# A hybrid decoder layer on eight cores: one DMA transpose for x1 in place of eight on TensorE, in a reordered step

## Chip, cores and metric

One Trainium2 chip, eight NeuronCores. Each core runs the same program on its own share of the batch: one prompt sequence of 2048 positions and 16 of the 128 sample rows. No core writes to another. The time is the device time of the slowest core in microseconds; lower is better.

## What is computed

One layer over a tile of 128 positions by 1024 channels. Cut to what matters:

```python
h = rms_norm(x, norm_pre)
z = h @ w_in                      # 7 blocks of 512 columns: su, sv, sg, rq, rk, rv, rg
su, sv = gelu(z_su), gelu(z_sv)
a_out = silu(sg) * spatial_gating(su, layer_norm(sv))   # W_s (128x128, causal) per group
q, k = rotary(rq), rotary(rk) * RET_DK ** -0.5
o, s_final = retention(q, k, rv, s0)                    # chunkwise, state per head
b_out = silu(rg) * group_norm(o)
mix = concatenate([a_out, b_out]) @ w_out
x1 = x + rms_norm(mix, norm_post)
y = x1 + sigmoid(x1 @ w_ple_gate) * (p @ w_ple_proj)
```

x1 is needed twice: as it is in the last line, and transposed (channels on the partitions) as the stationary operand of the product with w_ple_gate, in bf16.

## The kernel before, in words

Each core has 17 tiles of 128 positions: 16 of its prompt sequence and, as tile 8 of the order (SPOS), one of its 16 sample rows by 8 positions. The kernel is written by hand, one program per engine, with semaphores between them; the order of calls in each program is the order on that engine. Weights are loaded in fp32, cast to bf16 and stay in SBUF. Tiles 0 to 3 go through a head in which the weights arrive; tile 4 follows. From then on `for p in range(5, LAST)` runs one step per tile (LAST is 16, whose step is written out behind the loop, with a tail). A step works on three tiles at once: p is projected (seven z blocks, rotary, scores, retention state, o), u = p - 1 goes through the spatial gate, the transposes of its mix and the out projection, and w = p - 2 through the gate and PLE product and is stored.

The TensorE program in a step, before (the line numbers are those of the profile): z(q) (L533); gate(w) (L662) into the pair of PSUM banks G0, G1; sgu(u) (L617); ple(w) (L674); z(k); mixtr(u), eight transposes (L625, L627); z(v); out_half(u) 0 (L641) into G0; qktr(p), eight transposes (L541, L543); state(p) (L558); out_half(u) 1 into G1; scores(p) (L550); z(sv); o(p) (L570, L572); z(su), z(rg), z(sg); x1tr(u), eight transposes of 128x128 (L648). The z blocks alternate between two banks, each of eight matmuls of 512 columns. In the steps behind the sample tile up to three `state_sample` (L608) for the 16 sample states stand between the blocks.

mixtr, qktr and x1tr share one PSUM bank, from which ScalarE copies: mixTa (L1008), qkTa (L999) and x1Ta (L1018), which puts the transposed x1 into the tile's buffer A. `gate(w)` waits for x1Ta.

x1 is made on VectorE in three instructions: the out product times rstd2 and gain into BA[0] (L1322), added to X (L1325), and cast to bf16 into the tile's buffer QK (L1327). It waits for rstd2, which GpSimd makes in two instructions (L1621, L1623) of the sum of squares of ScalarE's sq2 (L1014). VectorE's order behind `scores`: sc(p) (L1261), gn(p) (L1283, L1287), x1(u), ln(p) (L1230, L1232), ot(p) (L1300), vx(p) (L1242, L1250; in the sample tile L1242, L1246, L1248, where the second raises svn to the value that v_out waits for). ScalarE switches its table twice a step: before gelu (sva, L960) and before silu (rga, L980).

SP issues all large DMAs in one order. In iteration p: load_xT(p + 1), load_rope(p + 1), load_x(p + 1), load_p(p + 1), each behind a wait that its buffer is free; the sample states' us_load (L357) and us_store (L362); store_y(p - 2) (L348); in iteration 8 also v_out (L443), behind a wait for svn. GpSimd does rot, vh (L1588), the casts of xT and pT, susg, mixb and small statistics.

Of the kernel before, what the change touches and what calls it, by code (L numbers as in the profile page):

```python
# [24 lines left out]
NPOS = NCH + 1  # L25
# [36 lines left out]
for _i, (_n, _c, _s, _e) in enumerate(PIECES):  # L62
# [11 lines left out]
        "xtA sq vb qkTa sva sua rga sga sbf mixTa sq2 x1Ta th castA "  # L74
# [44 lines left out]
def rot_n(p, b):  # L119

    if p < 4:
        return p + 4 * (b == "k")
    return 8 + 2 * (p - 4) + (b == "k")

# [7 lines left out]
def build_program():  # L132
# [29 lines left out]
    with stack:  # L162
# [137 lines left out]
        def sync_program(e):  # L300
# [48 lines left out]

            def us_load(b):  # L350
# [75 lines left out]
            for p in range(5, NPOS):  # L426
                if 5 < p < LAST:
# [3 lines left out]
                    load_p(p + 1)  # L431
                if p == SPOS + 1:
                    for b in range(7):
                        us_load(b)
# [26 lines left out]
        def tensor_program(e):  # L461
# [189 lines left out]
            def gate(p, pair):  # L651
                c = T[p]
                e.wait_ge(sem["x1Ta"], p + 1)
# [163 lines left out]
            for p in range(5, LAST):  # L817
                u, w = p - 1, p - 2
                ups = updates(p)
                if p == 5:  # L820
                    e.wait_ge(sem["th"], 3)
                    z(p, "q")
                    e.wait_ge(sem["yg"], 3)
                else:
                    z(p, "q")
# [4 lines left out]
                z(p, "k")  # L830
# [3 lines left out]
                z(p, "v")  # L834
# [5 lines left out]
                e.wait_ge(sem["yg"], w + 1)  # L840
                if not T[p].sample:
                    state(p)
                if len(ups) > 2:
                    state_sample(ups[2])
                out_half(u, G[1], 1)
                scores(p, G[2])
                z(p, "sv")
# [8 lines left out]
                z(p, "su")  # L856
# [5 lines left out]
                x1tr(u)  # L862

            p, u, w = LAST, LAST - 1, LAST - 2
            z(p, "q")
            gate(w, PAIR_A)
# [3 lines left out]
            z(p, "k")  # L870
            mixtr(u)
            z(p, "v")
# [26 lines left out]
            for n in range(2):  # L899
                e.wait_ge(sem["x1"], p + 1 + n)  # L900
                e.wait_ge(sem["x1Ta"], p + n)
# [4 lines left out]
            for j in range(2):  # L906
# [4 lines left out]
                for k in range(8):  # L911
                    if j == 0 and k % 4 == 0:
                        e.wait_ge(sem["x1Ta"], p + 1 + k // 4)
# [4 lines left out]
        def scalar_program(e):  # L918
# [18 lines left out]
            def sq(p):  # L937
# [3 lines left out]
                if p > 4:  # L941
                    e.wait_ge(sem["x1tr"], p - 3)
                e.activation(out=flat(c.QK), in_=c.X, func=AF.Square, accum_out=c.ssq).then_inc(sem["sq"], 1)
# [61 lines left out]

            def mixTa(p):
# [9 lines left out]
            def x1Ta(p):  # L1016
                e.wait_ge(sem["x1tr"], p + 1)
# [109 lines left out]
            for p in range(5, LAST):  # L1127
                u, w = p - 1, p - 2
                th(w, PAIR_A)
                mixTa(u)  # L1130
                vb(p, zb(p, "v"))
                qkTa(p)
                if not T[p].sample and T[p].t < NCH - 1:
                    sbf(T[p].t)
                sq2(u, PAIR_A)
                sva(p, zb(p, "sv"))
                sua(p, zb(p, "su"))
                sq(p + 1)
                rga(p, zb(p, "rg"))
                sga(p, zb(p, "sg"))  # L1140
                x1Ta(u)
            p, u, w = LAST, LAST - 1, LAST - 2
            th(w, PAIR_A)
            mixTa(u)
            vb(p, zb(p, "v"))
# [22 lines left out]
            for n in range(2):  # L1168
                e.wait_ge(sem["x1tr"], p + 1 + n)
# [8 lines left out]
        def vector_program(e):  # L1178
# [298 lines left out]
            for p in range(5, LAST):  # L1477
                u, w = p - 1, p - 2
                ups = updates(p)
                rab(p, "q", zb(p, "q"))  # L1480
# [373 lines left out]
```

## Time and profile before

| what | value |
|---|---|
| median of 3 runs | 446.9 us (446.4 to 446.96) |
| profiled execution | 446.31 us |
| span of its slowest core (5) | 444.4 us; the other cores 441.9 to 444.4 |
| granted TensorE clock, mean of a core | 0.991 to 0.997 |
| busy share: PE, DVE, ACT, POOL | 92%, 70%, 53%, 51% |
| DMA queue of SP | 64.2 MB, 46.3% of 16 engines' span |

The page gives one execution. Its busy times are sums over the whole span; a stretch of the loop is read in the windows, and an engine's own order in its timeline, where a bracket behind a row is the idle time before it and what ended it. A matmul of 512 columns is shown with 0.38 us, but one starts every 0.216 us: the ends of matmuls are modelled, so distances between starts are used.

### The profile page before, as it was taken

What the parts mean: (1) busy time and instruction counts of PE and PEld (TensorE: products, weight loads), DVE (VectorE), ACT (ScalarE), POOL (GpSimd) and SP (SyncE); (2) the same over time, 40 slices, a digit from 0 to 9 for tenths busy, and PEclk for the clock granted to TensorE, in tenths of its full rate; (3) what the DMA queues carried; (4) which work ended last, traced back from release to release, by engine and by line L of the source; (5) the groups of instructions that cost most, each with busy time, mean ns of one, the idle gap of its engine ahead of it and who ended that gap; (6) DMA issues with size and microseconds to landing.
All of it is one profiled execution on the core that took longest, in us unless ns stands there. A gap on an engine that the chain in (4) does not pass through costs nothing.

```text
span 444.4 us, 8584 instructions; the slowest of 8 cores (441.9 to 444.4 us)
## 1 busy us (share of the span) xinstructions
PE 406.7 (92%) x2528; PEld 204.0 (46%) x2528; DVE 313.2 (70%) x662; ACT 235.4 (53%) x311; POOL 225.4 (51%) x316
## 2 busy tenths in 40 slices
PE   3898896789899999999998999999999999999974
PEld 2443443344444445454554545454545454444531
DVE  1387899866876575757569777777777867566656
ACT  3545874768432655545462736455464737282542
POOL 0745076756433676767527264636354463826520
PEclk9899999899999999999999999999999999999999
DMA  7999988985326625147118636454432514100102
GB/s 205 311 309 319 325 230 232 317 268 184 142 108 201 182 44 171 32 122 140 49 35 274 194 117 189 121 166 132 130 119 64 174 46 148 47 2 14 58 0 95
DMA packets 30508, 66.83 MB, mean 150 GB/s; under 512 B 2944, under 2 KB 10112, under 8 KB 30464
## 3 DMA queue, kind: packets, MB, share of 16 engines
q1 hardware_dynamic: 28160, 64.20, 46.3%
q0 software_dynamic: 2304, 2.10, 3.0%
q8 instruction: 21, 0.34, 0.3%
q14 instruction: 23, 0.19, 0.1%
HBM read 54.75 MB, written 13.63 MB: 154 GB/s over the span
## 4 chain that ended last, share of the span: by engine, by line
PE 67%; DVE 10%; DMA 8%; issue 7%; POOL 5%; ACT 2%; SPq 0%; DVEq 0%; POOLq 0%; ACTq 0%
PE ps_z L533 32%; PE ps_g L662 11%; PE ps_g L641 8%; DMA s_xst<-w_in 3%; DMA s_stage<-w_out 2%; DMA s_x<-x 2%; DVE s_tmp L1224 2%; PE ps_g L674 2%; PE ps_t L648 1%; POOL s_kr L1579 1%; POOL s_vh L1588 1%; PE ps_z L507 1%; DVE s_ba L1332 1%; DMA s_pst<-pT 1%; PE ps_g L608 1%
## 5 line engine op out<-in xcount | busy, mean ns | idle before, releaser
L533 PE MATMUL ps_z<-s_win,s_xt 128*128 128x512 bf16 x672 | 156.8, 379 | 1.2 <-ACT s_ba L1024 0.5
L533 PEld LDWEIGHTS ps_z<-s_win,s_xt 128*128 128x128 bf16 x672 | 62.3, 98 | 73.7 <-issue 7.8
L641 PE MATMUL ps_g<-s_wout,s_xt 128*128 128x512 bf16 x240 | 56.0, 379 | 0.7 <-DVE s_ba L1322 0.7
L662 PE MATMUL ps_g<-s_wgate,s_xt 128*128 128x512 bf16 x224 | 50.6, 379 | 1.1 <-DVE s_ba L1322 1.1
L1024 ACT ACTIVATE s_ba<-ps_g 128x1024 f32<-128x1024 f32 x14 | 14.3, 1023 | 53.3 <-PE ps_g L662 50.4
L1579 POOL TENSOR_TENSOR s_kr<-s_tmp 128x512 bf16<-128x512 f32 x15 | 23.6, 1572 | 29.4 <-DVE s_tmp L1224 29.3
L507 PE MATMUL ps_z<-s_win,s_xt 128*128 128x512 bf16 x128 | 31.8, 394 | 5.4 <-ACT s_tmp L980 2.6
L662 PEld LDWEIGHTS ps_g<-s_wgate,s_xt 128*128 128x128 bf16 x224 | 21.9, 98 | 27.1 <-issue 1.3
L641 PEld LDWEIGHTS ps_g<-s_wout,s_xt 128*128 128x128 bf16 x240 | 22.2, 98 | 26.3 <-issue 1.1
L1008 ACT ACTIVATE s_xt<-ps_t 128x1024 bf16<-128x1024 bf16 x16 | 16.4, 1023 | 29.2 <-PE ps_t L627 29.2
L1594 POOL TENSOR_SCALAR s_stat<-s_stat 128x1 f32<-128x1 f32 x17 | 4.4, 261 | 51.8 <-DVE s_stat L1232 51.8
L1309 DVE TENSOR_TENSOR ps_g<-ps_g,s_cf 128x512 f32<-128x512 f32 x17 | 11.8, 696 | 22.2 <-PE ps_g L617 22.2
L1274 DVE SCALAR_TENSOR_TENSOR s_Sst<-s_Sst,ps_g 128x128 f32<-128x128 f32 x60 | 13.2, 281 | 18.8 <-PE ps_g L558 18.7
L999 ACT ACTIVATE s_qk<-ps_t 128x1024 bf16<-128x1024 bf16 x15 | 15.3, 1019 | 19.8 <-PE ps_t L543 19.8
L1283 DVE BATCH_NORM_STATS2 s_stat<-ps_g 128x6 f32<-128x128 f32 x64 | 14.2, 284 | 15.2 <-PE ps_g L572 15.2
L1300 DVE TENSOR_SCALAR s_tmp<-ps_g,s_stat 128x128 f32<-128x128 f32 x64 | 21.9, 404 | 3.8 <-POOL s_stat L1604 3.2
L1621 POOL TENSOR_SCALAR s_stat<-s_stat 128x1 f32<-128x1 f32 x15 | 4.4, 295 | 36.2 <-ACT s_xt L1014 34.5
L1322 DVE SCALAR_TENSOR_TENSOR s_ba<-ps_g,s_stat,s_gpost 128x1024 f32<-128x1024 f32 x15 | 18.9, 1263 | 4.5 <-POOL s_stat L1623 4.5
L1337 DVE TENSOR_TENSOR s_x<-s_x,s_ba 128x1024 f32<-128x1024 f32 x15 | 21.7, 1448 | 0.4
L1610 POOL TENSOR_TENSOR s_su<-s_su,s_tmp 128x512 f32<-128x512 f32 x17 | 21.4, 1265 | 0.9 <-ACT s_tmp L995 0.9
L960 ACT ACT_TABLE_LOAD x13 | 16.7, 1283 | 9.8 <-PE ps_z L533 9.8
L1579 POOL TENSOR_TENSOR s_qr<-s_tmp 128x512 bf16<-128x512 f32 x15 | 19.2, 1282 | 5.1 <-DVE s_tmp L1224 5.1
(218 smaller groups left out, 840.7 us busy)
## 6 DMA issues: line engine op xcount, KB each, us to landing
s_stage<-w_in SPq DMA_DIRECT2D x17, 512.0 KB, 11.3
s_x<-x SPq DMA_DIRECT2D x16, 512.0 KB, 5.9
yp<-s_x SPq DMA_DIRECT2D x14, 512.0 KB, 3.0
s_xst<-xT SPq DMA_DIRECT2D x13, 512.0 KB, 5.9
s_ba<-w_in SPq DMA_DIRECT2D x7, 512.0 KB, 10.9
s_ba<-w_out SPq DMA_DIRECT2D x6, 512.0 KB, 5.8
s_stage<-st SPq DMA_DIRECT2D x10, 256.0 KB, 4.7
ss_out<-s_stage SPq DMA_DIRECT2D x10, 256.0 KB, 5.9
```

The lines of the kernel that those rows point to most:

```text
L507: m = e.matmul(out=bank, lhsT=T[p].A[:, k, :], rhs=win[:, k, nb * 512:(nb + 1) * 512], start=(k == 0), stop=(k == 7))
L533: m = e.matmul(out=Z[n % 2], lhsT=T[p].A[:, k, :], rhs=win[:, k, nb * 512:(nb + 1) * 512], start=(k == 0), stop=(k == 7))
L641: m = e.matmul(out=bank, lhsT=c.A[:, k, :], rhs=wout[:, k, n * 512:(n + 1) * 512], start=(k == 0), stop=(k == 7))
L662: m = e.matmul(out=pair[:, n * 512:(n + 1) * 512], lhsT=c.A[:, k, :], rhs=wgate[:, k, n * 512:(n + 1) * 512], start=(k == 0), stop=(k == 7))
L960: e.activation(out=c.sv, in_=bank, func=AF.Gelu_apprx_tanh, scale=c.rstd).then_inc(sem["sva"], 1)
L999: e.activation(out=T[p].QK, in_=PTv, func=AF.Copy).then_inc(sem["qkTa"], 1)
L1008: e.activation(out=T[p].A, in_=PTv, func=AF.Copy).then_inc(sem["mixTa"], 1)
L1300: m = e.tensor_scalar(out=c.ot[:, h * 128:(h + 1) * 128], in0=o4[:, h, :], scalar1=c.gmv[h][:, 0:1], scalar2=c.grs[:, h:h + 1], op0=ALU.su ...
L1322: e.scalar_tensor_tensor(out=BA[0][:], in0=pair, scalar=c.rstd2, in1=gpost[:], op0=ALU.mult, op1=ALU.mult).then_inc(sem["bt"], 1)
L1337: e.tensor_tensor(out=c.X, in0=c.X, in1=BA[1][:], op=ALU.add).then_inc(sem["y"], 1)
L1579: e.tensor_tensor(out=c.QR if b == "q" else c.KR, in0=TMP[2 * (n % 2)][:], in1=TMP[2 * (n % 2) + 1][:], op=ALU.add).then_inc(sem["rot"], 1)
L1610: e.tensor_tensor(out=c.SU, in0=c.SU, in1=c.sg, op=ALU.mult).then_inc(sem["susg"], 1)
```

## The change

x1 of tiles 4 to 14 is transposed by one `dma_start_transpose` per tile, issued by SP from buffer QK into buffer A, in place of x1tr's eight transposes on TensorE and x1Ta's copy on ScalarE. Tiles 0 to 3, 15 and 16 keep the old way; `x1_n` counts those. `gate(w)` waits for the DMA's semaphore x1D. sq, which writes its squares into QK as a throwaway output, waits for the transpose that read it.

The step's order changes too. TensorE: z(k) directly behind z(q), ahead of gate; z(v) and z(sv) one place earlier each; state(p) behind scores(p). VectorE: rab(k) behind rab(q); ln and vx ahead of sc, S and x1; gn and ot last. ScalarE: two one-column activations `table` that bring the gelu and the silu table ahead of the operand; sva earlier, sq last. GpSimd: norm(p) between the two rot, lnrs before rstd2, grs last. SP: x1D(p - 2) behind the loads of iteration p and ahead of us_load, us_store and store_y. The last step (16) has z(k) and z(v) moved in the same way, norm(p) between its two rot, and no x1tr of tile 14 before it. Left out of the diff: the semaphores' names, and `x1_n` in the waits of the last two tiles.

```diff
--- before.py
+++ after.py
@@ -121,6 +121,11 @@
     if p < 4:
         return p + 4 * (b == "k")
     return 8 + 2 * (p - 4) + (b == "k")
+
+
+def x1_n(p):
+
+    return p if p < 4 else 4 + p - (NPOS - 2)
 
 
 def updates(p):
@@ -346,6 +351,11 @@
                 e.wait_ge(sem["y"], p + 1)
                 dst = ys if c.sample else yp[c.t * 128:(c.t + 1) * 128, :]
                 e.dma_start(out=dst, in_=c.X).then_inc(d_y[c.s], 16)
+
+            def x1D(p):
+
+                e.wait_ge(sem["x1"], p + 1)
+                e.dma_start_transpose(out=T[p].A, in_=flat(T[p].QK)).then_inc(sem["x1D"], 16)
 
             def us_load(b):
 
@@ -429,6 +439,8 @@
                     load_rope(p + 1)
                     load_x(p + 1)
                     load_p(p + 1)
+                if p > 5:
+                    x1D(p - 2)
                 if p == SPOS + 1:
                     for b in range(7):
                         us_load(b)
@@ -650,7 +662,10 @@
 
             def gate(p, pair):
                 c = T[p]
-                e.wait_ge(sem["x1Ta"], p + 1)
+                if 3 < p < LAST - 1:
+                    e.wait_ge(sem["x1D"], 16 * (p - 3))
+                else:
+                    e.wait_ge(sem["x1Ta"], x1_n(p) + 1)
                 for n in range(2):
                     for k in range(8):
                         if p == 0 and n == 0:
@@ -819,32 +834,32 @@
                 ups = updates(p)
                 if p == 5:
                     e.wait_ge(sem["th"], 3)
-                    z(p, "q")
+                z(p, "q")
+                z(p, "k")
+                if p == 5:
                     e.wait_ge(sem["yg"], 3)
-                else:
-                    z(p, "q")
                 gate(w, PAIR_A)
                 e.wait_ge(sem["ot"], u + 1)
                 sgu(u, G[4])
                 ple(w, PAIR_B)
-                z(p, "k")
+                z(p, "v")
                 mixtr(u)
                 if len(ups) > 0:
                     state_sample(ups[0])
-                z(p, "v")
+                z(p, "sv")
                 if len(ups) > 1:
                     state_sample(ups[1])
                 e.wait_ge(sem["th"], w + 1)
                 out_half(u, G[0], 0)
                 qktr(p)
-                e.wait_ge(sem["yg"], w + 1)
-                if not T[p].sample:
-                    state(p)
                 if len(ups) > 2:
                     state_sample(ups[2])
                 out_half(u, G[1], 1)
+                e.wait_ge(sem["yg"], w + 1)
                 scores(p, G[2])
-                z(p, "sv")
+                if not T[p].sample:
+                    state(p)
+                z(p, "su")
                 if T[p].sample:
                     e.wait_ge(sem["mixa"], u + 1)
                     q_states(0)
@@ -853,23 +868,21 @@
                         e.wait_ge(sem["usd"], ups[-1] + 1)
                     e.wait_ge(sem["mixa"], u + 1)
                     o(p, G[4])
-                z(p, "su")
                 z(p, "rg")
                 if T[p].sample:
                     q_states(1)
                     o_sample(p)
                 z(p, "sg")
-                x1tr(u)
 
             p, u, w = LAST, LAST - 1, LAST - 2
             z(p, "q")
+            z(p, "k")
             gate(w, PAIR_A)
             e.wait_ge(sem["ot"], u + 1)
             sgu(u, G[4])
             ple(w, PAIR_B)
-            z(p, "k")
+            z(p, "v")
             mixtr(u)
-            z(p, "v")
             z(p, "sv")
             e.wait_ge(sem["mixTa"], u + 1)
             qktr(p)
...
...
@@ -938,8 +951,10 @@
 
                 c = T[p]
                 e.wait_ge(d_x[c.s], 16 * (c.use + 1))
-                if p > 4:
+                if 4 < p < 8:
                     e.wait_ge(sem["x1tr"], p - 3)
+                elif p > 7:
+                    e.wait_ge(sem["x1D"], 16 * (p - 7))
                 e.activation(out=flat(c.QK), in_=c.X, func=AF.Square, accum_out=c.ssq).then_inc(sem["sq"], 1)
 
             def xtA(p):
@@ -1003,6 +1018,12 @@
                 e.wait_ge(sem["S"], t + 1)
                 e.activation(out=Sbf[(t + 1) % 2][:], in_=Sst[:], func=AF.Copy).then_inc(sem["sbf"], 1)
 
+            def table(func, n):
+
+                if n > 0:
+                    e.wait_ge(sem["tab"], n)
+                e.activation(out=stat[4][:, 63:64], in_=cfs("ident")[:, 0:1], func=func).then_inc(sem["tab"], 1)
+
             def mixTa(p):
                 e.wait_ge(sem["mixtr"], p + 1)
                 e.activation(out=T[p].A, in_=PTv, func=AF.Copy).then_inc(sem["mixTa"], 1)
@@ -1014,7 +1035,7 @@
                 e.activation(out=flat(c.A), in_=pair, func=AF.Square, accum_out=c.ssq2).then_inc(sem["sq2"], 1)
 
             def x1Ta(p):
-                e.wait_ge(sem["x1tr"], p + 1)
+                e.wait_ge(sem["x1tr"], x1_n(p) + 1)
                 e.activation(out=T[p].A, in_=PTv, func=AF.Copy).then_inc(sem["x1Ta"], 1)
 
             def th(p, pair):
@@ -1127,22 +1148,23 @@
             for p in range(5, LAST):
                 u, w = p - 1, p - 2
                 th(w, PAIR_A)
+                vb(p, zb(p, "v"))
                 mixTa(u)
-                vb(p, zb(p, "v"))
+                table(AF.Gelu_apprx_tanh, 2 * (p - 5))
+                sva(p, zb(p, "sv"))
                 qkTa(p)
+                sq2(u, PAIR_A)
+                sua(p, zb(p, "su"))
+                table(AF.Silu, 2 * (p - 5) + 1)
                 if not T[p].sample and T[p].t < NCH - 1:
                     sbf(T[p].t)
-                sq2(u, PAIR_A)
-                sva(p, zb(p, "sv"))
-                sua(p, zb(p, "su"))
-                sq(p + 1)
                 rga(p, zb(p, "rg"))
                 sga(p, zb(p, "sg"))
-                x1Ta(u)
+                sq(p + 1)
             p, u, w = LAST, LAST - 1, LAST - 2
             th(w, PAIR_A)
+            vb(p, zb(p, "v"))
             mixTa(u)
-            vb(p, zb(p, "v"))
             sva(p, zb(p, "sv"))
             sua(p, zb(p, "su"))
             rga(p, zb(p, "rg"))
...
@@ -1478,44 +1500,39 @@
                 u, w = p - 1, p - 2
                 ups = updates(p)
                 rab(p, "q", zb(p, "q"))
+                rab(p, "k", zb(p, "k"))
                 bias(u, G[4])
                 mixa(u, G[4])
                 if u == SPOS:
                     vm()
                 yg(w, PAIR_B)
-                rab(p, "k", zb(p, "k"))
                 if len(ups) > 0:
                     usd(ups[0])
                 y(w)
                 if len(ups) > 1:
                     usd(ups[1])
-                if not T[p].sample:
-                    S(p)
-                else:
+                ln(p)
+                if T[p].sample:
                     qm()
                 if len(ups) > 2:
                     usd(ups[2])
+                if not T[p].sample:
+                    vx(p)
                 sc(p, G[2])
+                if not T[p].sample:
+                    S(p)
+                x1(u, PAIR_A)
                 if T[p].sample:
-                    x1(u, PAIR_A)
-                    ln(p)
                     vx(p)
-                    gn(p, G[4])
-                else:
-                    gn(p, G[4])
-                    x1(u, PAIR_A)
-                    ln(p)
-                    ot(p, G[4])
-                    vx(p)
-                if T[p].sample:
-                    ot(p, G[4])
+                gn(p, G[4])
+                ot(p, G[4])
             p, u, w = LAST, LAST - 1, LAST - 2
             c = T[p]
             rab(p, "q", zb(p, "q"))
+            rab(p, "k", zb(p, "k"))
             bias(u, G[4])
             mixa(u, G[4])
             yg(w, PAIR_B)
-            rab(p, "k", zb(p, "k"))
             y(w)
             e.wait_ge(sem["qk"], p + 1)
             e.tensor_copy(out=c.QK, in_=PTv).then_inc(sem["qkTa"], 1)
@@ -1705,10 +1722,12 @@
                     susg(u)
                     mixb(u)
                 rot(p, "q")
+                if p > 5:
+                    norm(p)
+                rot(p, "k")
                 xTc(p + 1)
-                rot(p, "k")
+                pT(p + 1)
                 vh(p)
-                pT(p + 1)
 
                 if p == SPOS - 3:
                     for b in range(3):
@@ -1720,6 +1739,7 @@
                     e.wait_ge(d_y[4], 16)
                     for b in range(8, 12):
                         q_state(b)
+                lnrs(p)
                 rstd2(u)
                 if p == SPOS - 3:
                     for b in range(3, 5):
@@ -1734,17 +1754,12 @@
                 if p == SPOS - 1:
                     for b in range(12, 16):
                         q_state(b)
-                if T[p].sample:
-                    lnrs(p)
-                    grs(p)
-                else:
-                    grs(p)
-                    lnrs(p)
-                norm(p + 1)
+                grs(p)
             p, u = LAST, LAST - 1
             susg(u)
             mixb(u)
             rot(p, "q")
+            norm(p)
             rot(p, "k")
             vh(p)
             lnrs(p)
```

## Rows read from the trace of the kernel before

**Rows 1.** The page, part 1: busy time of each engine over the span

```profile
PE 406.7 (92%) x2528; PEld 204.0 (46%) x2528; DVE 313.2 (70%) x662; ACT 235.4 (53%) x311; POOL 225.4 (51%) x316
```

**Rows 2.** Windows, one per step (6, 9, 12): stretch, length, busy time, clock

```profile
161.03:184.36 23.33, 22.87 (x142) 11.37 (x140) 15.35 (x33) 12.65 (x16) 16.18 (x25) 1.00 0.38 97
...
231.83:258.10 26.27, 24.16 (x154) 12.05 (x152) 21.42 (x52) 12.66 (x16) 13.90 (x20) 1.00 0.73 221
...
306.29:330.30 24.01, 23.94 (x153) 12.01 (x152) 18.30 (x45) 12.66 (x16) 11.98 (x18) 1.00 0.47 142
```

**Rows 3.** Timeline of PE, step 6: start, duration, line, [idle before]

```profile
160.87 3.62 PE L662 MATMUL ps_g<-s_wgate,s_stage 128*128 128x512 bf16 x16
...
171.33 0.39 PE L543 MATMUL ps_t<-s_identb,s_kr 128*128 128x128 bf16 x4
172.11 0.38 PE L558 MATMUL ps_g<-s_vh,s_kr 128*128 128x128 bf16 x4 [0.39 <-POOL s_vh L1588]
...
174.06 0.39 PE L550 MATMUL ps_g<-s_qk 128*128 128x128 bf16 x4
...
176.45 5.54 PE L533 MATMUL ps_z<-s_win,s_xt 128*128 128x512 bf16 x24
181.83 0.61 PE L648 MATMUL ps_t<-s_identb,s_qk 128*128 128x128 bf16 x8
182.47 1.89 PE L533 MATMUL ps_z<-s_win,s_xt 128*128 128x512 bf16 x8
```

**Rows 4.** Chain of waits, step 12 (an update step): start, time on it, line

```profile
315.17 0.32 PE ps_g L608 x4
...
322.55 1.73 PE ps_z L533 x8
```

**Rows 5.** Timeline of ACT and POOL, step 6: square, gelu's table, rstd2

```profile
174.31 1.02 ACT L1014 ACTIVATE s_xt<-ps_g 128x1024 bf16<-128x1024 f32 x1
...
176.25 1.28 ACT L960 ACT_TABLE_LOAD   x1 [0.82 <-PE ps_z L533]
...
175.93 0.57 POOL L1623 TENSOR_TENSOR s_stat<-s_stat,s_mhalf 128x1 f32<-128x1 f32 x1
```

**Rows 6.** Timeline of DVE, step 6: x1's first instruction, ln, vx's last

```profile
178.02 1.25 DVE L1322 SCALAR_TENSOR_TENSOR s_ba<-ps_g,s_stat,s_gpost 128x1024 f32<-128x1024 f32 x1
...
181.31 0.69 DVE L1230 BATCH_NORM_STATS2 s_stat<-s_tmp 128x6 f32<-128x512 f32 x1
...
184.27 0.69 DVE L1250 TENSOR_TENSOR s_vx<-s_tmp,s_gln 128x512 bf16<-128x512 f32 x1
```

**Rows 7.** DMA issues of the span: engine, count, size, us to landing

```profile
yp<-s_x SPq DMA_DIRECT2D x2, 256.0 KB, 2.5
...
sp_out<-s_Sst SPq DMA_DIRECT2D x1, 256.0 KB, 3.3
...
s_cf<-cf SPq DMA_DIRECT2D x1, 64.0 KB, 1.8
```

**Rows 8.** End of step 8: timeline of DVE and SP, then DMA issues 229:232

```profile
225.19 0.69 DVE L1327 CAST s_qk<-s_x 128x1024 bf16<-128x1024 f32 x1
...
228.65 0.69 DVE L1246 TENSOR_TENSOR s_tmp<-s_tmp,s_gln 128x512 f32<-128x512 f32 x1
...
229.73 0.34 SPq L443 DMA_DIRECT2D v_out<-s_tmp  x1
...
231.60 0.38 SPq L342 DMA_DIRECT2D s_pst<-pT  x1
...
v_out<-s_tmp SPq DMA_DIRECT2D x1, 256.0 KB, 3.9
...
s_pst<-pT SPq DMA_DIRECT2D x1, 128.0 KB, 6.4
```

**Rows 9.** Timeline of PE, step 9: idle before two of the state_sample

```profile
239.69 0.38 PE L608 MATMUL ps_g<-s_stage 32*128 32x128 bf16 x4 [1.14 <-DVE s_stage L1356]
...
242.81 0.38 PE L608 MATMUL ps_g<-s_stage 32*128 32x128 bf16 x4 [0.91 <-DVE s_su L1366]
```

More of the change, by code:

```diff
@@ L73 @@
         "xt z_q z_k z_v z_sv z_su z_rg z_sg qk sc u o sgu mixtr out x1tr gate ple qp us "
-        "xtA sq vb qkTa sva sua rga sga sbf mixTa sq2 x1Ta th castA "
+        "xtA sq tab vb qkTa sva sua rga sga sbf mixTa sq2 x1Ta x1D th castA "
         "identb xtD rab bns ln svn vx scd S gns gagg ot bias mixa bt xs x1 yg y castD qm vm usd "
@@ L900, in tensor_program @@
                 e.wait_ge(sem["x1"], p + 1 + n)
-                e.wait_ge(sem["x1Ta"], p + n)
+                e.wait_ge(sem["x1Ta"], x1_n(p) + n)
                 for k in range(4 * n, 4 * n + 4):
@@ L912, in tensor_program @@
                     if j == 0 and k % 4 == 0:
-                        e.wait_ge(sem["x1Ta"], p + 1 + k // 4)
+                        e.wait_ge(sem["x1Ta"], x1_n(p) + 1 + k // 4)
                     m = e.matmul(out=[G[2], G[0]][j], lhsT=T[p].A[:, k, :], rhs=wgate[:, k, j * 512:(j + 1) * 512], start=(k == 0), stop=(k == 7))
@@ L1168, in scalar_program @@
             for n in range(2):
-                e.wait_ge(sem["x1tr"], p + 1 + n)
+                e.wait_ge(sem["x1tr"], x1_n(p) + 1 + n)
                 e.activation(out=T[p].A[:, 4 * n:4 * n + 4, :], in_=PTv[:, 4 * n:4 * n + 4, :], func=AF.Copy).then_inc(sem["x1Ta"], 1)
```

## Prediction

> **What bounds the kernel now.** I read the page first: PE is busy for 92% of the span, the next engine for 70% [rows 1]. Then the windows, one per step of the loop over tiles (a step is the stretch from one tile's gate to the next one's). An ordinary step takes 23.3 us with 22.9 us of PE busy, a step that also updates three sample states 24.0 with 23.9, always at the full granted clock [rows 2]. The reader is to see that there is hardly any idle TensorE time inside a step: in the loop the step's length is the sum of TensorE's instructions plus small stalls. Only the step behind the sample tile (231.8 to 258.1) holds 2.1 us of PE idle. So an edit here can pay only by taking instructions off TensorE or by closing a stall, and anything that makes TensorE wait for longer than it saved costs in full.
>
> **The stalls of a step.** TensorE's timeline of step 6 [rows 3]: the last qk transposes start at 171.33 and need 0.22, yet `state` starts at 172.11, held up by GpSimd's `vh`: 0.56 us lost. The 24 matmuls of su, rg and sg occupy 5.38 (176.45 to 181.83) where three blocks of 1.73 [rows 4] make 5.19: 0.19 lost, since rg needs the bank of sv, whose gelu sits behind a 1.28 us table load [rows 5]. The eight transposes of x1 occupy 181.83 to 182.47, 0.64 us.
>
> **What the change takes off TensorE.** x1tr of tiles 4 to 14 goes out of steps 5 to 15: 11 x 0.64 = 7.0 us, all of it on the path, because TensorE has no idle time that it lay in. ScalarE's copy of 1.02 us goes too; ScalarE is busy for 12.7 of 23.3 us [rows 2], so that is worth nothing by itself. `state` now comes behind `scores`, a block and more later, so the 0.56 goes in the steps that have it (5, 6, 7 and 15; the update steps have none). The table loads are drawn forward to stand before the operand is there (two tiny activations per step, of some 0.2 us each on an engine with 10 us idle): the 0.19 goes. The new order costs something too: on VectorE `sc` now stands behind `vx(p)`, which waits for gelu, bn_stats and GpSimd's `lnrs`. I lay the durations of step 6 behind each other in the new order, counted from the step's z(q): TensorE ends z(sv) at 11.9; ScalarE, after mixTa (until 11.7), the table load (1.28) and its tiny activation, ends gelu at 13.9; from ln's start to vx's end it is 3.65 us now, 181.31 to 184.96 [rows 6], GpSimd's part within, so vx ends at 17.5, `sc` (0.7) at 18.2, S (0.9) at 19.1. TensorE comes to `o` at 18.0: about 0.3 us of stall in an ordinary step, none in an update step, where TensorE is 1.0 us later. The ordinary step becomes 23.33 - 0.64 - 0.56 - 0.19 + 0.3 = 22.2 us, the update step 24.0 - 0.64 - 0.19 = 23.15. Over the loop: steps 5, 6, 7, 15: 4 x 1.1; the sample step 0.64; the step after it 0.64; steps 10 to 13 0.9 each; step 14, with one update, 0.95. Sum 10.3 us, if the DMA transposes are never late.
>
> **What the change adds: a wait of `gate` for a DMA.** The loop of dependences is gate(w), ..., out_half(u), sq2, rstd2, x1(u), x1D(u), and gate(u) in the next step. Now gate starts at 160.87 and the second out half ends at 174.06 [rows 3], 13.2 us. Between them the new order has as many z blocks (v and sv for k and v), but not `state` with its 0.22 and its stall: 12.4. From there to x1: ScalarE's square starts at 174.31, 0.25 behind it, and GpSimd has the result at 176.5 [rows 5], 2.4 us behind the out half. VectorE is free of ln, vx, sc and S at 19.1, where the out half ends at 15.9 (3.46 + 12.4): 3.3 us behind it, so it is VectorE that decides. x1 itself is three instructions from 178.02 until ln starts at 181.31, 3.4 us with the end of the cast [rows 6]. Gate to the end of x1: 12.4 + 3.3 + 3.4 = 19.1 us. With L for the time from x1's cast to the start of gate, a step takes max(22.2, 19.1 + L): **3.1 us of L are covered** by the rest of the old step, z(q) and z(k). In an update step three `state_sample` of 0.33 [rows 4] lie in the same stretch of TensorE, VectorE is then ready only 2.5 behind the out half, and it is max(23.15, 19.35 + L): 3.8 us covered. Gates of steps 6, 7, 8, 15 and 16 have the first window, those of 10 to 14 the second.
>
> **How long L is.** No transpose by DMA is in this trace. Its nearest rows are stores of the same 256 KB out of SBUF onto a quiet queue [rows 7]: the halves of the last y land 2.5 us after issue, sp_out, which is written in pieces of 512 bytes, 3.3, v_out 3.9 (others are issued behind it). SP wakes in under 0.1 us and TensorE needs about 0.1 behind a semaphore. The lower bound is 2.6. The upper one: 64 KB alone land in 1.8 us [rows 7]; if the eight 128x128 blocks went one after another at that, 8 x 1.8 = 14.4. The transfer is cut finest of all, so sp_out and v_out are nearer than y: I take 3.6 plus 0.1, L = 3.7. That is 0.6 over the first window (5 x 0.6 = 3.0 us) and within the second.
> The Trainium skill, page "DMA: Bandwidth & Descriptors", section "Latency and other measured facts", puts the effective bandwidth of a transposing DMA at 261 GB/s, hence an estimate of 1.0 us for 256 KB, so that it would behave as a copy: the sum would then hold no 3.0 us. No row here can show it.
>
> **The queue that it is moved into.** SP issues x1D(p-2) behind load_xT, load_rope, load_x and load_p of the same iteration, and ahead of us_store, us_load and store_y. For nearly all steps these loads have been issued long before x1 ends (rope, x and pT wait for events in the middle of a step), so SP stands ready at the wait; behind it, the state stores of 3 pairs begin about 8 us later than now and each load waits for its store, but store_y would be due at 13 us of the step and the pairs, started at 0.5, are through by about then. I cost that at nothing; if it ran over by 2 us, the load of x would land 2 us later, and GpSimd's norm has more slack than that. One iteration is different. In iteration 8 SP waits for the sample tile's second `svn` to store v_out, and only then comes to iteration 9: in the trace the instruction is at 228.65, 3.5 us behind x1's cast at 225.19; v_out is issued at 229.73, and four loads (1.25 MB) follow until 231.98 [rows 8]. x1D(7) stands behind all five. In the new order x1 ends 21.7 us after z(q), svn at 23.1, the fourth load is out at 25.5 and lands as pT does in that burst, 6.4 us after its issue (25.2) [rows 8], at 31.6; x1D(7), next in the same queue, lands perhaps 0.8 later, at 32.4. Step 8 is about 23.5 long, so gate(7) would be ready at 27.0: **a stall of 5.4 us**, once. Of the 2.1 us of idle in step 9 [rows 9] the second (0.91 before a `state_sample`, behind VectorE) goes, since rab(k) has left that stretch; net +4.5. Bounds: 0, if the queue serves x1D beside the loads and SP's order costs only what z(q) and z(k) cover, to 7.
>
> **Sum.** The profiled execution took 446.31 us, its span 444.4, 1.9 around it; the median of the three runs is 446.9, 0.6 above, and I add to that. 446.9 - 10.3 + 4.5 + 3.0 = **444.1 us**. In general 441.1 + 5 max(0, L - 3.1) + 5 max(0, L - 3.8). It breaks even at L = 4.0: the forecast stands 0.3 us from that point. The tail behind step 16 keeps its order and is left as it is.
>
> **Rivals.**
> A, the copy-like transpose: L up to 3.1, as the y halves' 2.5 would have it: 441; with the stall of step 9 away too, 437. For it: a quiet queue at the step's end. Against it: sp_out, cut finer than y, takes 3.3, and v_out 3.9 at the same size.
> B, slower, the wait for x1D takes the place of what was removed: from L = 4.0 on the loop gate - x1 - x1D - gate is longer than TensorE's instructions, and each us of L costs 10: L = 4.5 gives 451.6, L = 5 gives 456.6, L = 6 gives 466.6. For it: 6.4 us is what a small transfer takes here as soon as others are beside it, and the state stores are issued right behind x1D in steps 11 to 15.
> C, slower, blocks one after another: L of 8 to 14.4, hence 487 to 551. For it there is only that one instruction makes eight square blocks; against it the rows, where 256 KB cost little more than 64. The Trainium skill, page "VectorE: DVE Perf Modes", section "The three transpose paths", gives 1309 ns for one 128x128 block by DMA against 390 ns on TensorE; an estimate by that is 10.5 us for eight in a row, which would speak for this rival.
> D, the transposes are off TensorE, but the order costs more than 0.3 us a step (VectorE's ln, vx, sc, S ahead of x1, with GpSimd's norm between the two rot): up to 1 us x 10 steps, 447 to 454, with x1D itself in time. TensorE's wait would then be for VectorE or GpSimd, in front of o or mixtr.
>
> **How the numbers follow.** Forecast (L 3.2 to 3.9, step 9 stalled): 0.30, 442 to 446. A: 0.20, 437 to 442. B: 0.28, of which half up to L = 5. C: 0.14. D: 0.08. The smallest difference that can be measured is 0.2%, 0.9 us, so 446.0 to 447.8 is "the same": 0.07 of it, from the forecast's upper end, B's lower end and D. Faster: 0.49; slower: 0.44. The range leaves out C and B beyond L = 6 (together 0.2): 437 to 467. As cases of both signs hold the chance, the likeliest one's own range is 442 to 446.
>
> **What would show it.** In TensorE's timeline no transposes of s_qk by the line of x1tr in steps 5 to 15, and none of the idle before `state`. The wait of TensorE before gate: if the forecast holds, about 0.6 us in steps 6, 7, 8, 15 and 16, none in 10 to 14, over 4 in step 9. The landing of the transposing DMA: 3.6. Step lengths of 22.8 and 23.2. Wrong would be: landings over 4 us in steps without other traffic (B, C), idle in front of `o` of more than 0.5 (D), or no stall in step 9, which would say that the queue doesn't hold x1D(7) back.

## The result, and the profile after

The changed kernel takes 449.7 us (median of 19 runs) beside 446.96 for the one before (19 runs): ratio 1.0046, 95% interval 1.0025 to 1.0066. It is slower by 0.46%, a little more than the interval would allow for no change; 444.1 was forecast. The profiled execution took 450.45 us, its slowest span is 448.9. Here and below a time is the median of all runs, while a ratio is taken over the runs in which neither die fell into its slower state (its cores at a lower clock), beside the kernel before in the same session, whose own median was 446.96 to 448.8.

From the page of the kernel after:

```profile
PE 401.0 (89%) x2394; PEld 200.3 (45%) x2440; DVE 310.4 (69%) x662; ACT 226.4 (50%) x322; POOL 218.0 (49%) x316
...
PEclk9899999899999999999797999999999999999999
...
L677 PE MATMUL ps_g<-s_wgate,s_xt 128*128 128x512 bf16 x220 | 55.9, 409 | 9.5 <-DMA s_xt<-s_qk 8.2
```

TensorE is busy for 5.7 us less than in [rows 1], and gate's matmuls now stand behind 8.2 us of waiting for the transposing DMA (and 2.2 more for tile 4's, which writes a buffer of another name). Their mean went from 379 to 409 ns, and two slices of PEclk read 7: the clock dropped. Windows of the slowest core (6) from gate to gate, columns as in [rows 2]:

```profile
164.35:186.62 22.27, 22.09 (x131) 10.90 (x134) 13.17 (x29) 11.82 (x17) 13.61 (x23) 1.00 0.45 113
186.62:212.39 25.77, 22.03 (x130) 10.86 (x133) 18.54 (x39) 11.82 (x17) 19.59 (x28) 0.98 0.62 123
212.39:243.33 30.94, 26.31 (x185) 12.83 (x189) 16.07 (x36) 11.41 (x16) 12.57 (x20) 0.89 0.29 86
243.33:269.16 25.83, 25.67 (x141) 12.20 (x145) 15.58 (x42) 11.82 (x17) 7.38 (x13) 0.89 0.46 153
269.16:292.33 23.17, 22.96 (x143) 11.59 (x144) 17.99 (x45) 11.82 (x17) 11.27 (x18) 1.00 0.50 160
...
362.44:384.75 22.31, 22.15 (x135) 11.24 (x136) 16.35 (x37) 11.82 (x17) 11.28 (x18) 1.00 0.40 124
```

The ordinary step is 22.3 us (22.2 worked out, 23.3 before), the update step 23.17 (23.15 and 24.0): there the change pays all that it promised. The last row is the step with a single state update. TensorE's idle time around `o` in the ordinary step is 0.4 us, where 0.3 was forecast. The change gives its gain back in the three windows from 186.62 to 269.16, which hold the sample tile and its neighbours: 82.5 us where the same core of the kernel before has 73.8. TensorE of this core there (its timeline: start, length, engine, line, the wait ahead in brackets):

```profile
212.39 6.39 PE L677 MATMUL ps_g<-s_wgate,s_xt 128*128 128x512 bf16 x16 [3.40 <-DMA s_xt<-s_qk]
...
243.33 6.28 PE L677 MATMUL ps_g<-s_wgate,s_xt 128*128 128x512 bf16 x16 [4.36 <-DMA s_xt<-s_qk]
```

SP's queue on the same core, x1D(6) (the transposing DMA of tile 6) first, then the sample step up to x1D(7):

```profile
205.42 1.33 SPq L358 DMA_TRANSPOSE s_xt<-s_qk  x1
...
234.78 0.34 SPq L455 DMA_DIRECT2D v_out<-s_tmp  x1
...
236.66 0.38 SPq L347 DMA_DIRECT2D s_pst<-pT  x1
237.14 1.24 SPq L358 DMA_TRANSPOSE s_xt<-s_qk  x1
```

DMA issues of this core with their median time to landing: x1D(6), x1D(7), and the ten of tiles 5 to 14 together:

```profile
s_xt<-s_qk SPq DMA_TRANSPOSE x1, 6.8
...
s_xt<-s_qk SPq DMA_TRANSPOSE x1, 6.1
...
s_xt<-s_qk SPq DMA_TRANSPOSE x10, 3.1
```

Two transposes are late. x1D(7) was issued at 237.14, 3.7 us behind x1's cast (233.45), after v_out and four loads, as forecast from [rows 8], and landed 6.1 later. x1D(6) was issued at once (205.42) and took 6.8 us; on the eight cores 4.4 to 7.5, where the median is 3.1. Behind each stall the 16 matmuls of gate take 6.3 in place of 3.6 [rows 3]. The two windows in which these slow gates stand show a granted clock of 0.89: TensorE, having stood idle, runs a while at the lower of its two levels (1.2 and 2.4 GHz). Two more are a little late: x1D(4) landed in 3.2 to 5.6 us, and x1D(11) in 3.9 to 4.3 on four cores, which cost 0.3 to 0.8 us of waiting there. Which core is unlucky changes from run to run: the eight spans go from 438.5 to 448.9 (441.9 to 444.4 before), and the time is that of the slowest. The fastest core gained 3.4 us, the slowest lost 4.5.

### The profile page after: what moved, and what is told of

Its sections match the earlier page's. It is cut to its first block, busy times and chain, and to the rows that moved or that the text cites. A ratio compares the mean times of both kernels' runs of the same rounds, so it can differ in the third digit from the quotient of the medians.

```text
span 448.9 us, 8394 instructions; the slowest of 8 cores (438.5 to 448.9 us)
## 1 busy us (share of the span) xinstructions
PE 401.0 (89%) x2394; PEld 200.3 (45%) x2440; DVE 310.4 (69%) x662; ACT 226.4 (50%) x322; POOL 218.0 (49%) x316
## 4 chain that ended last, share of the span: by engine, by line
PE 53%; DMA 16%; DVE 12%; issue 8%; POOL 5%; ACT 4%; SPq 1%; DVEq 0%; POOLq 0%; ACTq 0%
PE ps_z L545 22%; PE ps_g L677 11%; PE ps_g L653 6%; DMA s_stage<-w_in 6%; DMA s_xt<-s_qk 4%; DMA s_ba<-w_in 2%; PE ps_g L689 2%; DMA s_stage<-w_out 2%; DVE s_ba L1344 2%; DMA s_stage<-s_stage 1%; DMA s_pst<-pT 1%; PE ps_g L620 1%; DVE s_x L1347 1%; PE ps_z L505 1%; POOL s_stat L1621 1%
## 5 line engine op out<-in xcount | busy, mean ns | idle before, releaser
L545 PE MATMUL ps_z<-s_win,s_xt 128*128 128x512 bf16 x651 | 150.8, 379 | 1.9 <-ACT s_ba L1045 0.5
L545 PEld LDWEIGHTS ps_z<-s_win,s_xt 128*128 128x128 bf16 x672 | 63.8, 98 | 71.8 <-issue 1.0
L677 PE MATMUL ps_g<-s_wgate,s_xt 128*128 128x512 bf16 x220 | 55.9, 409 | 9.5 <-DMA s_xt<-s_qk 8.2
L519 PE MATMUL ps_z<-s_win,s_xt 128*128 128x512 bf16 x123 | 30.5, 393 | 5.7 <-ACT s_tmp L995 2.8
L1619 POOL TENSOR_TENSOR s_stat<-s_stat 128x4 f32<-128x4 f32 x17 | 3.8, 222 | 62.5 <-DVE s_stat L1309 62.5
L653 PEld LDWEIGHTS ps_g<-s_wout,s_xt 128*128 128x128 bf16 x240 | 22.2, 98 | 26.6 <-issue 1.5
L1611 POOL TENSOR_SCALAR s_stat<-s_stat 128x1 f32<-128x1 f32 x17 | 4.3, 251 | 46.9 <-DVE s_stat L1254 46.8
L1605 POOL TENSOR_TENSOR s_vh<-s_vb,s_cf 128x512 bf16<-128x512 bf16 x15 | 17.6, 1176 | 19.4 <-ACT s_vb L988 19.4
L1633 POOL TENSOR_TENSOR s_kr<-s_tmp 128x512 bf16<-128x512 f32 x16 | 21.2, 1328 | 5.3 <-DVE s_tmp L1322 4.6
L1035 ACT ACTIVATE s_xt<-ps_g 128x1024 bf16<-128x1024 f32 x14 | 14.3, 1024 | 16.8 <-PE ps_g L653 16.8
L1252 DVE BATCH_NORM_STATS2 s_stat<-s_tmp 128x6 f32<-128x512 f32 x17 | 11.8, 694 | 14.7 <-ACT s_tmp L975 14.7
L988 ACT ACTIVATE s_vb<-ps_z,s_stat 128x512 bf16<-128x512 f32 x15 | 10.3, 685 | 21.6 <-PE ps_z L545 21.6
```

The costliest lines, as they stand in the source:

```text
L519: m = e.matmul(out=bank, lhsT=T[p].A[:, k, :], rhs=win[:, k, nb * 512:(nb + 1) * 512], start=(k == 0), stop=(k == 7))
L545: m = e.matmul(out=Z[n % 2], lhsT=T[p].A[:, k, :], rhs=win[:, k, nb * 512:(nb + 1) * 512], start=(k == 0), stop=(k == 7))
L653: m = e.matmul(out=bank, lhsT=c.A[:, k, :], rhs=wout[:, k, n * 512:(n + 1) * 512], start=(k == 0), stop=(k == 7))
L677: m = e.matmul(out=pair[:, n * 512:(n + 1) * 512], lhsT=c.A[:, k, :], rhs=wgate[:, k, n * 512:(n + 1) * 512], start=(k == 0), stop=(k == 7))
L1605: e.tensor_tensor(out=h4(c.VH), in0=h4(c.VB), in1=wk.unsqueeze(2).to_broadcast([128, 4, 128]), op=ALU.mult).then_inc(sem["vh"], 1)
L1633: e.tensor_tensor(out=c.KRB, in0=c.ot, in1=c.g2, op=ALU.mult).then_inc(sem["mixb"], 1)
```

## The experiments

Theory: the order and the transposes pay as worked out; two collisions (SP's own order for x1D(7), GpSimd's loads of the sample states for x1D(6)) and the clock they cost eat it. Rivals: the traffic is slow whoever goes first; the reordered step as such costs.

**x1D(7) ahead of v_out and of the loads.**

```diff
-                if p > 5:
+                if p > 5 and p != SPOS + 1:
                     x1D(p - 2)
...
                 if p == SPOS:
+                    x1D(SPOS - 1)
                     e.wait_ge(sem["svn"], SPOS + 2)
```

> Only x1D(7) is moved: SP issues it in iteration 8 right behind store_y(6), ahead of the wait for svn, the v_out store and the four loads of iteration 9. Theory Q (SP's order holds x1D(7) back): in the changed kernel it is issued 3.7 us behind x1's cast and lands 6.0 us after that, TensorE stands idle 4.3 us before gate(7) and then runs the 16 gate matmuls in 6.3 us in place of 3.5 at a lower granted clock. Then here it is issued within 0.1 us of the cast, lands in 3.1 to 4, no idle before gate(7), gate(7) in 3.6: about 7 us less, some 442.5 to 443.5 us. Rival H (the transpose of this tile is slow because memory traffic of the loads is slow, whoever is first): issue early, but landing still 6 or more, at least 2 us of idle stay, 446 or more. Rival D (the reordered step as such costs): no change, 449 to 450.

Measured: 443.5 us, ratio 0.9939 (0.9908 to 0.997). x1D(7) is issued 0.08 behind the cast and lands in 3.0 to 3.8 on six cores, 5.2 and 5.3 on the two that were latest through x1D(6). gate(7) takes 3.6 on all eight, with hardly any wait ahead of it. By the medians 6.2 us came back for one moved line, by the ratios 4.8, so for this tile the order of SP's queue was the larger cause; rival H holds for two cores in part.

**States 12 to 15 later.** The four loads go from step 7, behind rstd2, to step 8, behind vh.

```diff
                 vh(p)
+                if p == SPOS:
+                    for b in range(12, 16):
+                        q_state(b)
...
-                if p == SPOS - 1:
-                    for b in range(12, 16):
-                        q_state(b)
```

> Only GpSimd's four loads of sample states 12 to 15 are moved, from step 7 (behind rstd2, just ahead of x1D(6)) to step 8 behind vh(8). Theory S: x1D(6), which lands in 4.4 to 7.5 us on the eight cores where the undisturbed ones take 3.0, is held up by those loads; here it lands in under 4 on all cores and the 1.4 to 4 us of idle before gate(6), with the slower gate behind it, go. The slowest of eight cores gains most: 3 to 5 us, 445 to 447. The loads now stand ahead of q_states(1) by some 8 us and are in time. Rival: it was the load of x(9), on SP's own queue (landing 9.5 us), that held it up: then x1D(6) still lands in 5 or more and the time stays at 449 to 450.

Measured: 443.87 us, ratio 0.9924 (0.9881 to 0.9968). x1D(6) lands in 3.1 to 3.5 on six cores, in 4.7 and 4.5 on two (5.9 and 7.5 there before). In the changed kernel these loads (landing 7.7) and SP's load of x(9) (9.6) were both under way when x1D(6) was issued; moving the first alone took most of the delay away.

**Both moves.**

> Both moves. If the two late transposes and the clock they cost are the whole of what ate the gain, the times add: 449.7 - 7 - 4 = 438 to 440 us, the step lengths outside steps 7 to 9 unchanged (22.3 and 23.2), and the spread between cores (438 to 449 in the changed kernel) shrinks to 3 us. If the order costs something that the stalls hid, it stays above 442.

Measured: 439.71 us, ratio 0.9817 (0.9768 to 0.9866), and in a second session 440.32, 0.9819 (0.9793 to 0.9845). So 7.3 us under the kernel before and 10 under the changed one: the two collisions are the loss. By the medians the gains singly, 6.2 and 5.8, make 12 and overlap a little; by the ratios they are 1.1 and 1.2% and together 2.3%, so whether they overlap is not shown. The spans go from 430.1 to 436.0. Windows of core 7 (steps from gate(6), gate(7), gate(9)):

```profile
206.27:229.91 23.64, 23.64 (x189) 12.20 (x188) 17.05 (x38) 11.41 (x16) 14.89 (x22) 1.00 0.33 72
229.91:256.66 26.75, 24.81 (x145) 12.01 (x144) 20.92 (x49) 11.93 (x17) 11.39 (x18) 0.94 0.62 204
279.83:303.00 23.17, 23.17 (x145) 11.59 (x144) 17.98 (x45) 11.82 (x17) 11.27 (x18) 1.00 0.53 160
```

The sample step is 23.64 (30.94 above). The step after it keeps one stall, VectorE's vm before the first `state_sample`, 1.94 us (core 0):

```profile
237.07 0.38 PE L621 MATMUL ps_g<-s_stage 32*128 32x128 bf16 x4 [1.94 <-DVE s_stage L1379]
```

On core 7 and one other the clock fell behind it and the step took 26.8, on the rest 25.2.

**The order alone, transposes on TensorE.** x1tr(w) stands behind z(q) of the next step, ScalarE's copy ahead of th; no DMA transposes.

```diff
                 z(p, "q")
+                if p > 5:
+                    x1tr(w)
                 z(p, "k")
...
+                if p > 5:
+                    x1Ta(w)
                 th(w, PAIR_A)
```

> The new order without the DMA: x1 of all tiles is transposed on TensorE as before the change, eight transposes placed behind z(q) of the next step, ScalarE's copy ahead of th. No x1D. Theory (order pays 0.56 + 0.19 - 0.3 per ordinary step and 0.19 per update step, the DMA pays 0.64): steps of 22.9 and 23.8, no late transposes, hence 446.9 - 0.45 x 4 - 0.2 x 6 - 0.9 (idle in step 9) = 443 us. Rival D (the order costs on VectorE or ScalarE): steps of 23.3 and 24.0 or more, 447 or above, idle in front of o or of gate, which would wait for ScalarE's copy.

Measured: 440.29 us, ratio 0.9836 (0.9784 to 0.9887); in the second session 441.26, 0.9834 (0.9806 to 0.9862). Steps of 22.53 and 23.62. The order alone brings 1.6%. It is worth more than I gave it (0.8 and 0.4 us a step, not 0.45 and 0.2), because TensorE's transposes now stand where they cost less: behind z(q) they occupy 0.45 us (on core 0 from 184.92 to 185.37), at their old place 0.64 [rows 3]. The DMA version's steps are shorter by that 0.45 in an update step (23.17), and by 0.2 to 0.45 in an ordinary one (22.3 for 22.53, and 22.42 for 22.86 in the last ordinary step), not by the 0.64 at which I priced x1tr.

**The old order with the DMA transposes**, both moves made. Against the kernel before, on TensorE, ScalarE and SP:

```diff
-                x1tr(u)
...
-                x1Ta(u)
...
+                if p > 5 and p != SPOS + 1:
+                    x1D(p - 2)
```

> The order of the kernel before, with x1D in place of x1tr and x1Ta, and both moves of e12 (x1D(7) ahead of v_out, states 12 to 15 in step 8). Here gate stands behind z(q) alone. From the trace of the kernel before, gate to the end of x1 takes 20.5 us (160.87 to 181.4) and 21.2 in an update step; with L = 3.2 the loop is 23.7 and 24.4, longer than the 23.3 and 24.0 of TensorE with its own transposes. Theory (the transposes alone don't pay, the order makes the cover): 0.4 x 10 slower, 449 to 452 us, TensorE idle 1 us or more before each gate. Rival (the gain of e12 is the DMA's, the order is neutral): 440 to 443.

Measured: 454.4 us, ratio 1.0144 (1.0125 to 1.0162), a little above what was expected; the steps are 23.77 and 24.46, as worked out (23.7 and 24.4). With gate one block behind x1 in place of two, the same DMA is not covered. But the wait before gate is 0.3 us, where I had expected 1 or more. TensorE of core 2 in an update step:

```profile
287.04 3.61 PE L678 MATMUL ps_g<-s_wgate,s_xt 128*128 128x512 bf16 x16
...
309.31 1.89 PE L546 MATMUL ps_z<-s_win,s_xt 128*128 128x512 bf16 x8 [0.48 <-ACT s_tmp L997]
311.51 0.81 PE L678 MATMUL ps_g<-s_wgate,s_xt 128*128 128x512 bf16 x3 [0.31 <-DMA s_xt<-s_qk]
```

The rest of the idle time stands ahead of z(q), which waits until ScalarE (L997, the silu of rg) has freed its bank. z(q) starts 22.27 us behind gate here and 22.29 in the kernel before (306.12 to 328.41 on core 5); in an ordinary step it is 21.60 in both (187.62 to 209.22 here, 160.87 to 182.47 in [rows 3]). So in the old order taking x1tr off TensorE did not bring z(q) forward at all: the 0.64 us turned into waiting for ScalarE. The DMA then makes the step 0.45 longer than before. An estimate from these rows: even a transpose that was never late would have brought nothing in that order.

**A longer L.** Two transposes of half the size ahead of x1D, into buffers that are idle then; gate waits for all.

```diff
+                if p > 4:
+                    e.dma_start_transpose(out=h4(T[p].VX), in_=flat(T[p].QK)[:, 0:512]).then_inc(sem["x1D"], 16)
+                    e.dma_start_transpose(out=h4(T[p].KRB), in_=flat(T[p].QK)[:, 512:1024]).then_inc(sem["x1D"], 16)
                 e.dma_start_transpose(out=T[p].A, in_=flat(T[p].QK)).then_inc(sem["x1D"], 16)
```

> e12_both with two transposes of half the size ahead of each x1D from tile 5 on, into buffers that are idle then (nothing reads them), so that x1D proper starts some 1.4 us later; gate waits for all three. It is to measure the cover. In the changed kernel gate to the end of x1 is 18.9 us in an ordinary step and 19.6 in an update step, TensorE's own sum 22.3 and 23.2, so 3.4 and 3.6 us of L are covered and L is 3.1 to 3.2. Theory (loop gate, out half, x1, x1D, gate): L becomes about 4.6, the steps 23.5 and 24.2, ten steps by 1.1: 449 to 452 us, with TensorE idle about 1 us before each gate. Rival (there is more slack than the windows say, or the transfers overlap): steps unchanged, 440.

Measured: 471.48 us, ratio 1.0528 (1.0494 to 1.0562), far over the 449 to 452 expected. SP of core 2:

```profile
282.14 1.19 SPq L359 DMA_TRANSPOSE s_vx<-s_qk  x1
283.38 1.26 SPq L360 DMA_TRANSPOSE s_kr<-s_qk  x1
284.69 1.30 SPq L361 DMA_TRANSPOSE s_xt<-s_qk  x1
```

A transpose of half the size keeps SP as long as a whole one, so x1D came 2.6 us later, not 1.4, and L was 5.9. The formula then stands: where the clock holds, the steps on core 2 are 24.5 (18.6 + 5.9) and 25.5 (19.6 + 5.9). Where TensorE's idle time of 2 us or more brought the clock down, they are 1.7 us longer still (26.3 to 26.5 for an ordinary one). My size of the delay was wrong, the loop was not.

**States 3 and 4 moved too**, from step 5 to step 6, beside both moves above.

```diff
                 if p == SPOS - 2:
-                    for b in range(5, 7):
+                    for b in range(3, 7):
                         q_state(b)
...
-                if p == SPOS - 3:
-                    for b in range(3, 5):
-                        q_state(b)
```

> e12_both with GpSimd's loads of states 3 and 4 also moved, from step 5 (just ahead of x1D(4), which landed in 3.1 to 4.5 us on the eight cores) to step 6. Theory: x1D(4) lands in 3.1 to 3.3 everywhere, up to 1 us less on the slowest core: 438.5 to 440 beside 439.7. Rival: the lateness of x1D(4) comes from SP's own loads of step 5: no change in its landing.

Measured: 440.94 us, ratio 0.9841 (0.9826 to 0.9857), no better than 0.9817. x1D(4) lands in 3.1 to 3.2 on seven cores, 3.9 on one, as the theory said; but x1D(5) now takes up to 4.8 (3.5 in the kernel with both moves), as step 6 holds two loads more. The collision was moved on, not removed.

**The wait before gate(7) filled** with 20 matmuls into the bank that gate overwrites, in the changed kernel.

```diff
+                if p == SPOS + 1:
+                    e.wait_ge(sem["bt"], w + 1)
+                    for k in range(20):
+                        e.matmul(out=G[k % 2], lhsT=T[p].A[:, k % 8, :], rhs=wgate[:, k % 8, 0:512], start=True, stop=True)
                 gate(w, PAIR_A)
```

> The changed kernel with 20 matmuls of 512 columns put before gate(7) in step 9, where TensorE stands idle for 4.3 to 4.8 us; they write the bank that gate overwrites, and nothing reads them. x1D(7) stays as late as it is. Theory K (of the stall of step 9 a part is the clock: the 16 matmuls of gate(7) take 6.0 to 6.3 us in place of 3.5, as TensorE had stood idle): gate(7) takes 3.6 to 4 here, 2 to 2.7 us less, 447 to 448 us. Rival (the slow gate comes of something else, such as reading buffer A while the DMA queue is busy): gate(7) still takes over 5.5, 449.5 to 450.5.

TensorE of core 6:

```profile
231.02 4.48 PE L844 MATMUL ps_g<-s_wgate,s_xt 128*128 128x512 bf16 x20
236.53 3.61 PE L677 MATMUL ps_g<-s_wgate,s_xt 128*128 128x512 bf16 x15 [1.03 <-DMA s_xt<-s_qk]
```

gate(7) takes 3.61 on all eight cores (5.3 to 6.5 without the filling), so the slow gate is the idle time's doing and not the buffer's or the queue's. The whole kernel took 450.61, ratio 1.0034 (1.0004 to 1.0064); 447 to 448 was expected, and beside 1.0046 the gain of 2 us can't be shown in the total. Its x1D(7) landed a little later (6.2 to 8.4 us for 6.0 to 8.0), which I can't explain.

**Hybrid.** The new order; tiles 4 to 7 transposed on TensorE, tiles 8 to 14 by x1D; the loads stay where the change has them.

```diff
-                if p > 5:
+                if p > 9:
                     x1D(p - 2)
...
                 z(p, "q")
+                if 5 < p < 10:
+                    x1tr(w)
...
+                if 5 < p < 10:
+                    x1Ta(w)
                 th(w, PAIR_A)
```

> The new order; tiles 4 to 7, beside whose transposes the sample states are loaded, are transposed on TensorE behind z(q) as in e3_order_pe, tiles 8 to 14 by x1D as in the changed kernel; the loads of the states stay where the change has them. Theory (the DMA transpose pays where the queue is quiet and loses where loads are under way): steps 5 to 8 as in e3 (22.5, 24.1), later ones as in e12 (22.3 and 23.17), no transpose over 4 us except by chance: 437.5 to 439.5 us, below both e12_both and e3_order_pe. Rival (e3 and e12 differ by less than the machine's spread, the slowest core being set elsewhere): 440, no difference.

Measured: 438.18 us, ratio 0.9777 (0.9749 to 0.9805), the fastest of all. All 56 transposes of the eight cores land in 3.0 to 3.2 us, and the spans go from 433.2 to 436.5. Its lead over the two others of the session (440.32, 441.26) is 0.4 to 0.6% by the ratios. The intervals of the ratios overlap with that of both moves, but all five of its runs (438.07 to 439.27) are below all five of that kernel (439.53 to 441.12).

## Why the prediction was wrong

It forecast 2.8 us faster and it is 2.8 slower; the time lies inside the range, the sign doesn't.

- **Step lengths** (22.2, 23.15): right, measured 22.3 and 23.17. The sum of 10.3 for the case without late transposes is too high by a little: its terms as listed make 10.2, and with the 0.83 that its own subtraction gives for an update step 9.9. With both moves the mean of the eight spans fell by 9.1 us (443.3 to 434.2, over the runs of the ratio), the time of the slowest by 7.3.
- **x1tr, "all of it on the path, because TensorE has no idle time that it lay in"**: wrong. In the old order it lay where TensorE would otherwise wait for ScalarE (the old order with the DMA: z(q) is no earlier), and in the new order it costs 0.45 us, not 0.64. That the step lengths came out all the same is luck in the split: the order was worth more than I gave it, and the transposes less.
- **The stall of step 9** (- 0.9, "since rab(k) has left that stretch"): wrong. With both moves 1.94 us of it are left, of 2.1 before. In the changed kernel all of it is gone (TensorE is busy for 25.67 of the 25.83 us of that step), I take it because VectorE catches up while gate(7) waits.
- **L = 3.7** and 3.0 us for it: mis-sized. On a quiet queue the transpose lands 3.0 to 3.1 us after its issue, and L is 3.3 to 3.4, which is just covered. The packets of one move at about 210 GB/s (256 KB in some 1.2 us), the rest of the 3.1 is issue and completion. Eight blocks in a row (rival C) are refuted. The Trainium skill, "DMA: Bandwidth & Descriptors", section "Latency and other measured facts", has 261 GB/s; the trace agrees in kind, a little below. The Trainium skill, "VectorE: DVE Perf Modes", section "The three transpose paths", gives 1309 ns for one block of 128x128, and the estimate of 10.5 us for eight that I made of it falls by the measured 3.1.
- **Cover** (3.1 and 3.8 us): right within 0.3. From gate to the end of x1 it is 18.6 to 18.9 and 19.6 us, so 3.4 and 3.6 are covered. The formula was tried where it binds, at L = 5.9 and, in the old order with its own constants, at 3.3.
- **x1D(7)**: place, cause and size right (5.4 us of stall forecast; 4.3 to 6.3 measured), and the run with it moved ahead shows it.
- **The step that failed** is what I drew from "For nearly all steps these loads have been issued long before x1 ends, so SP stands ready at the wait": one L of 3.7 for every tile but 7. The sentence holds (x1D(6) was issued at once), the conclusion doesn't. I looked at SP's order alone. GpSimd's loads of the sample states were under way beside it: those of step 7 are issued at 201.34 on core 6, 4 us ahead of x1D(6), which took 4.4 to 7.5 us to land and held gate(6) up by 1.0 to 4.1; moving them gave 5.8 us. The row of rival B, a small transfer that takes 6.4 beside others, was the right one, and it applies to the steps in which loads are under way.
- **Not in the sum at all**: the clock. A stall of over 3 us before gate(6) or gate(7) cost another 1.7 to 2.9 us in the gate behind it. I had seen "always at the full granted clock" and did not ask what the stall that I forecast would do to that.
- **The slowest of eight cores** takes the time. Landings that differ by core (4.4 to 7.5) hit their maximum, not their median.

On core 6: 441.1 (forecast with a covered L), + 2.3 (x1D(4), L 5.8 for 3.5), + 3.4 (before gate(6)), + 2 x 2.7 (clock), + 0.6 (x1D(11)), - 1 (gate(7) 4.4 for 5.4), - 1.5 (step 9: 23.2 without the clock, where the sum has 24.7) = 450.3, for 450.45 in the profiled execution.

## What to carry to other kernels

Taking work off the bound engine by a DMA puts that engine at the mercy of every queue: list the transfers of all issuers that are in flight at the moment at which it is issued, above all in the few irregular steps, since one late transfer undoes many covered ones. Price a stall of the matmul engine with the slower matmuls behind it. Before you price an instruction at its own length, look at what the next one would wait for without it: here eight transposes of 0.64 us hid a wait for ScalarE. And where a reordering and a new mechanism come together, run the order alone: here it brings most of the gain with the transposes left on TensorE, and the DMA adds to it only where the queue is quiet.

## What was not expected of the hardware

A DMA transpose of 128x1024 bf16 between SBUF buffers mostly holds SP for 1.22 to 1.26 us (2.7 at most) and lands in 3.0 to 3.1, one of 128x512 mostly holds it for 1.17 to 1.27 and lands in 2.4 to 2.5: the time on SP hardly depends on the size. Beside 128 KB loads that GpSimd issued and a load of x, the same 256 KB take 4.4 to 7.5 us (x1D(6)), behind v_out and four loads on SP's own queue 6.0 to 8.0 (x1D(7)). In the changed kernel idle stretches of TensorE of 1.0 to 2.4 us before gate(6) left the 16 matmuls at 3.61 us, and those of 3.3 to 4.1 us brought them to 5.3 to 6.5. But the length alone doesn't decide it: before gate(6) of the run with x1D(7) moved ahead, 2.44 us of idle brought them to 5.30 on one core and 2.61 left them at 3.61 on another, in the run with two transposes 2.1 us did the one or the other, and behind vm's 1.94 us two cores of eight lost clock and six didn't.
